# Expert rows packed by strips of 32 instead of by halves of 64

**Profile.** One profiled execution on the slowest core, in us unless ns is written; L12 is line 12 of the kernel. 1 busy time (PEld: TensorE's weight loads), 2 busy tenths in 40 slices (PEclk: granted clock), 3 DMA queues, 4 the chain that ended last, 5 costly groups with the idle time before them and its releaser, 6 DMA issues. The chain is left out here.

```text
span 1884.4 us, 23119 instructions
## 1 busy us (share of the span) xinstructions
PE 1780.2 (94%) x8719; PEld 916.1 (49%) x8719; DVE 577.3 (31%) x1154; ACT 309.1 (16%) x552; POOL 197.0 (10%) x309
## 2 busy tenths in 40 slices
PE   7999999899999997988799989999999999995997
PEld 4564554555566663444564445444444444442443
DVE  4301114333434354655222236111111111110565
ACT  1000001222223233322200114100000000000122
POOL 2000004200000002333100000100000000000330
PEclk9999999999999998999999998999999999998999
DMA  7012110344444529998722146899999999996342
GB/s 284 5 22 82 48 51 1 115 154 157 140 137 158 191 95 338 369 377 315 289 77 81 68 167 248 334 405 417 419 428 418 418 424 422 418 424 232 107 150 67
DMA packets 133089, 426.46 MB, mean 226 GB/s; under 512 B 24217, under 2 KB 62682, under 8 KB 120690
## 3 DMA queue, kind: packets, MB, share of 16 engines
q1 hardware_dynamic: 98242, 327.59, 45.6%
q0 software_dynamic: 19136, 66.63, 9.6%
q10 hardware_dynamic: 15600, 30.75, 4.3%
HBM read 374.14 MB, written 50.79 MB: 225 GB/s over the span
## 5 line engine op out<-in xcount | busy, mean ns | idle before, releaser
L2233 PE MATMUL psum<-arena 128*64 128x512 f32 (+1 forms) x1024 | 341.1, 595 | 1.4 <-DVE arena L2327 1.4
L902 PE MATMUL psum<-arena 128*128 128x384 f32 (+1 forms) x768 | 253.9, 476 | 3.9 <-ACT arena L933 3.9
L2233 PEld LDWEIGHTS psum<-arena 128*64 128x64 f32 (+1 forms) x1024 | 129.0, 163 | 179.1 <-issue 177.3
L902 PEld LDWEIGHTS psum<-arena 128*128 128x128 f32 x768 | 139.6, 191 | 77.5 <-issue 5.8
L2272 PE MATMUL psum<-arena 128*64 128x512 f32 (+1 forms) x512 | 171.7, 603 | 1.0 <-DVE arena L2341 1.0
L2272 PEld LDWEIGHTS psum<-arena 128*64 128x64 f32 (+1 forms) x512 | 66.6, 165 | 103.1 <-issue 103.1
L2592 PE MATMUL psum<-arena 128*128 128x512 f32 x256 | 113.7, 602 | 1.4 <-DVE arena L2618 1.4
L1692 PE MATMUL psum<-arena 128*128 128x512 f32 x256 | 113.0, 596 | 1.6 <-PEq L1513 1.6
L317 PE MATMUL psum<-arena 128*128 128x512 f32 x256 | 112.8, 598 | 0.0
L2327 DVE TENSOR_TENSOR arena<-psum,g_moe_rows 128x1024 f32<-128x1024 f32 x24 | 29.4, 1224 | 252.0 <-PE psum L2227 252.0
L2592 PEld LDWEIGHTS psum<-arena 128*128 128x128 f32 x256 | 48.8, 193 | 60.1 <-issue 60.1
(11 more groups left out here) (301 smaller groups left out, 1864.3 us busy)
## 6 DMA issues: line engine op xcount, KB each, us to landing
arena<-in_w_exp_gate SPq DMA_DIRECT2D x32, 2048.0 KB, 13.5
arena<-in_w_exp_up SPq DMA_DIRECT2D x32, 2048.0 KB, 14.1
arena<-in_w_exp_down SPq DMA_DIRECT2D x32, 2048.0 KB, 10.5
arena<-in_cache_v POOLq DMA_DIRECT2D x128, 256.0 KB, 9.1
arena<-in_cache_k SPq DMA_DIRECT2D x124, 256.0 KB, 9.5
arena<-in_w_in SPq DMA_DIRECT2D x24, 1024.0 KB, 6.1
moe_out<-arena ACTq DMA_DIRECT2D x24, 512.0 KB, 11.8
arena<-in_w_in SPq DMA_DIRECT2D x5, 2048.0 KB, 19.9
```

What stands on the lines that cost most here:

```text
L902: done = mm(c.bank[7][:, 0:b - a], WG[blk % 2][:, k, q * P:(q + 1) * P], HT[p // NCOL][:, k, :], start=(k == 0), stop=(k == KD - 1))
L2233: last = mm(out[rows_, :], XT[:, u % 2, k, rows_], c.ring_tile(LOAD[kind, u, r])[:, k, :], start=(k == 0), stop=(k == KD - 1))
```

**Starting point.**

| what | value |
|---|---|
| median time (2 runs, 1880.15 to 1880.64) | 1880.39 us |
| span of the profiled execution (the profiler's own clock; no other time is recorded for it) | 1884.4 us |
| TensorE (PE) busy | 1780.2 us, 94% |
| TensorE weight loads (PEld, overlap PE) | 916.1 us, 49% |
| VectorE (DVE) busy | 577.3 us, 31% |
| ScalarE (ACT) busy | 309.1 us, 16% |
| HBM traffic | 374.14 MB read, 50.79 MB written |

**Computes.**

```python
def hier_moe(h, ...):                 # h: (T, 1024)
...
    def run_block(args):              # 128 rows of one expert
        xi, e = args
        return (jax.nn.silu(xi @ w_g[e]) * (xi @ w_u[e])) @ w_d[e]   # (1024,512), (1024,512), (512,1024)
...
    out = jnp.zeros((T + 1, D), jnp.float32).at[slot_tok].add(yb.astype(jnp.float32) * slot_w[:, None])
```

**Patch.** The 22 units now hold 32 experts as follows: five experts have a unit of their own (128 slots); fourteen have a unit with 96 slots of their own, and the last 32 slots of two such units together hold one more expert (seven of these, 64 slots in all); six share three units by halves. A unit's strips are given by a list of (rank, first slot, slot behind the last). An expert with 96 slots appears in it twice, with 64 and with 32 rows, so a contraction step of such a unit is three products, of 64, 32 and 32 rows. Weights are still loaded once for each expert; a weight tile that two units read keeps its buffer until the second has read it, and the ring's plan gives a load the buffer whose last reader is earliest. The slot arithmetic on VectorE gains the cases of the new layout, and the overflow area grows from 20 to 25 blocks.

```diff
-NSINGLE = 16
-NPAIRED = (NE - NSINGLE) // 2
-NUNIT = NSINGLE + NPAIRED
+STRIP = 32
+HALF = P // 2
+NFULL, NTHREE, NSPLIT, NHALF = 5, 14, 7, 6
+NUNIT = NFULL + NTHREE + NHALF // 2
+FIRST_SPLIT = NFULL + NTHREE
+FIRST_HALF = FIRST_SPLIT + NSPLIT
 GROUP = 5
-NOVER = 20
+NOVER = 25
...
+def unit_plan():
+
+    full = [[(r, ((r, 0, P),))] for r in range(NFULL)]
+    split = []
+    for i in range(NSPLIT):
+        split.append([])
+        for b in (NFULL + 2 * i, NFULL + 2 * i + 1):
+            split[i].append((b, ((b, 0, HALF), (b, HALF, 3 * STRIP),
+                                 (FIRST_SPLIT + i, 3 * STRIP, P))))
+    half = [[(FIRST_SPLIT + j, ((FIRST_HALF + j, 0, HALF), (FIRST_HALF + NHALF // 2 + j, HALF, P)))]
+            for j in range(NHALF // 2)]
+    kinds = {"full": iter(full), "split": iter(split), "half": iter(half)}
+    order = ("full full half split split full half split split split full full split split half").split()
+    return [unit for kind in order for unit in next(kinds[kind])]
...
+def ring_plan():
+
+    steps = [("gate", 0), ("up", 0)]
+    for u in range(NUNIT):
+        steps += [("gate", u + 1), ("down", u), ("up", u + 1)]
+    steps = [(kind, u) for kind, u in steps if u < NUNIT]
+    last = {(kind, r): u for kind, u in steps for r in ranks_of(u)}
...
+    for kind, u in steps:
+        for r in ranks_of(u):
+            if (kind, r) in stream:
+                continue
+            s = free.index(min(free))
...
+            free[s] = steps.index((kind, last[kind, r]))
...
             def slot_free(i):
-                kind, u, _ = STREAM[i - RING]
-                sp.wait_ge(used[kind], u + 1)
+                kind, r = STREAM[i]
+                sp.wait_ge(used[kind], LAST_USE[kind, r] + 1)
...
-                ranks = UNITS[u][1]
-                n = P // len(ranks)
-                return [(r, slice(j * n, j * n + n)) for j, r in enumerate(ranks)]
+                return [(r, slice(a, b)) for r, a, b in UNITS[u][1]]
...
                 for k in ks:
                     for r, rows_ in strips(u):
-                        last = mm(out[rows_, :], XT[:, u % 2, k, rows_], c.ring_tile(LOAD[kind, u, r])[:, k, :],
+                        last = mm(out[rows_, :], XT[:, u % 2, k, rows_], c.ring_tile(LOAD[kind, r])[:, k, :],
                                   start=(k == 0), stop=(k == KD - 1))
```

More of the change, by code:

```diff
@@ L1772, with ranks_of, ring_at @@
+UNITS = unit_plan()
+def ranks_of(u):
+    return list(dict.fromkeys(r for r, _, _ in UNITS[u][1]))
 RING = 7
 RING_AT = T_AT - RING * WBLK
[L1774 to L1780, removed]
+def ring_at(s):
+    return RING_AT + (s + 4) % RING * WBLK
+def ring_plan():
[4 more added lines that the diff above has]
+    last = {(kind, r): u for kind, u in steps for r in ranks_of(u)}
+    stream, slot, before = [], [], []
+    free, holds = [-1] * RING, [None] * RING
+    for kind, u in steps:
[3 more added lines that the diff above has]
+            s = free.index(min(free))
+            before.append(holds[s])
+            holds[s] = len(stream)
+            free[s] = steps.index((kind, last[kind, r]))
+            stream.append((kind, r))
+            slot.append(s)
+    behind = sorted((s for s in range(RING) if ring_at(s) > RING_AT), key=lambda s: free[s])[:2]
+    return stream, slot, before, last, [(s, holds[s]) for s in behind]
@@ L1781, with nth_in_slot @@
+STREAM, SLOT, BEFORE, LAST_USE, BEHIND = ring_plan()
 NLOAD = len(STREAM)
+LOAD = {x: i for i, x in enumerate(STREAM)}
 FIXED = 5
 MOE_AT = W_AT
-def ring_at(i):
-    return RING_AT + (i + 4) % RING * WBLK
+def nth_in_slot(i):
+    return SLOT[:i + 1].count(SLOT[i])
+GATE_AT = [ring_at(s) for s, _ in BEHIND]
+SPARE = [RING_AT + n * WBLK for n in range(RING) if RING_AT + n * WBLK not in GATE_AT]
+LAST_AT = [a for a in SPARE[1:] if a + WBLK in SPARE][-1]
 def moe_weights(c):
@@ L1796, in tile @@
     def tile(i):
-        return view(c, ring_at(i), KF, D) if STREAM[i][0] == "down" else view(c, ring_at(i), KD, FF)
+        at = ring_at(SLOT[i])
+        return view(c, at, KF, D) if STREAM[i][0] == "down" else view(c, at, KD, FF)
     def load(eng, i):
-        kind, _, r = STREAM[i]
+        kind, r = STREAM[i]
         w, n = src[kind]
@@ L1803, in load @@
         eng.dma_start(tile(i), w[bass.ds(e * n, n), :].rearrange("(p k) n -> p k n", p=P)
-                      ).then_inc(c.ring_in[i % RING], 16)
+                      ).then_inc(c.ring_in[SLOT[i]], 16)
     c.load_expert, c.ring_tile = load, tile
@@ L1829, in stage_route @@
     extra, cum, over = take(NE), take(NE), take(NOVER + 1)
+    split, halved, second = take(NE), take(NE), take(NE)
     more, step8 = take(NE, NEG), take(NEG)
@@ L1832, in stage_route @@
     step_no = take(NOVER)
-    pick = take(NOVER, NE)
+    pick = GT.rearrange("p a b -> p (a b)")[:, 0:NOVER * NE].rearrange("p (s e) -> p s e", e=NE)
     lane, block_at, tok = take(P), take(NB), take(NT)
@@ L1871, in stage_route @@
     c.idx = view(c, T_AT + 40, NB)
-    c.over_i = view(c, T_AT + 84, NOVER + 1).bitcast(I32)
+    c.over_i = view(c, T_AT + 88, NOVER + 1).bitcast(I32)
+    assert NB <= 48 and NOVER < 28
     step, aux = c.sem("route_step"), c.sem("route_aux")
@@ L2093, in route_dve @@
         do(v.tensor_reduce(rank, GT, AX.X, ALU.add))
-        do(v.tensor_scalar(shift, rank, float(NSINGLE + NPAIRED), -float(P * NPAIRED - HALF), ALU.is_ge, ALU.mult))
-        do(v.scalar_tensor_tensor(out=first, in0=rank, scalar=float(P), in1=shift, op0=ALU.mult, op1=ALU.add))
-        do(v.tensor_scalar(shift, rank, float(NSINGLE), -float(HALF), ALU.is_ge, ALU.mult))
+        at_split = float(P * (NFULL - 2 * FIRST_SPLIT) + 3 * STRIP)
+        do(v.tensor_scalar(split, rank, float(FIRST_SPLIT), None, ALU.is_ge))
+        do(v.tensor_scalar(halved, rank, float(FIRST_HALF), None, ALU.is_ge))
+        tt(split, split, halved, ALU.subtract)
+        do(v.tensor_scalar(first, rank, float(P), at_split, ALU.mult, ALU.add))
+        tt(shift, first, split, ALU.mult)
+        do(v.scalar_tensor_tensor(out=first, in0=rank, scalar=float(P), in1=shift, op0=ALU.mult, op1=ALU.add))
+        do(v.scalar_tensor_tensor(out=first, in0=halved, scalar=-float(P * NSPLIT), in1=first, op0=ALU.mult, op1=ALU.add))
+        do(v.tensor_scalar(shift, rank, float(FIRST_HALF + NHALF // 2), -float(P * NHALF // 2 - HALF), ALU.is_ge, ALU.mult))
+        tt(first, first, shift, ALU.add)
+        do(v.tensor_scalar(second, split, -4064.0, 4096.0, ALU.mult, ALU.add))
+        do(v.tensor_scalar(shift, rank, float(NFULL), -float(STRIP), ALU.is_ge, ALU.mult))
+        do(v.tensor_scalar(halved, rank, float(FIRST_SPLIT), -float(STRIP), ALU.is_ge, ALU.mult))
+        tt(shift, shift, halved, ALU.add)
         do(v.scalar_tensor_tensor(out=excess, in0=cnt, scalar=-float(P), in1=shift, op0=ALU.add, op1=ALU.subtract))
@@ L2109, in route_dve @@
         tt(jump, jump, first, ALU.subtract)
+        do(v.scalar_tensor_tensor(out=jump, in0=split, scalar=-float(P - STRIP), in1=jump, op0=ALU.mult, op1=ALU.add))
         do(v.tensor_scalar(shift, shift, float(P), None, ALU.add))
@@ L2116, in route_dve @@
         tt(POS, POS, FAR, ALU.add)
+        tt(TMP, place, over_tiles(second, NE), ALU.is_ge)
+        do(v.scalar_tensor_tensor(out=POS, in0=TMP, scalar=float(P - STRIP), in1=POS, op0=ALU.mult, op1=ALU.add))
         for r in range(2):
@@ L2180, in slot_free @@
             def slot_free(i):
-                kind, u, _ = STREAM[i - RING]
-                sp.wait_ge(used[kind], u + 1)
+                kind, r = STREAM[i]
+                sp.wait_ge(used[kind], LAST_USE[kind, r] + 1)
             for i in range(RING, NLOAD):
-                slot_free(i)
+                slot_free(BEFORE[i])
                 c.load_expert(sp, i)
@@ L2191, in _ @@
             for half in range(2):
-                slot_free(NLOAD + half)
+                slot_free(BEHIND[half][1])
                 sp.dma_start(c.wpg[half], c.w_ple_gate[:, :, half * 512:half * 512 + 512]).then_inc(c.final_in, 16)
@@ L2208, in strips @@
             def strips(u):
-                ranks = UNITS[u][1]
-                n = P // len(ranks)
-                return [(r, slice(j * n, j * n + n)) for j, r in enumerate(ranks)]
+                return [(r, slice(a, b)) for r, a, b in UNITS[u][1]]
             def landed(kind, u):
-                for r in UNITS[u][1]:
-                    i = LOAD[kind, u, r]
-                    pe.wait_ge(c.ring_in[i % RING], 16 * (i // RING + 1))
+                for r in ranks_of(u):
+                    i = LOAD[kind, r]
+                    pe.wait_ge(c.ring_in[SLOT[i]], 16 * nth_in_slot(i))
             def transposes(u):
@@ L2271, in down @@
                         for r, rows_ in strips(u):
-                            last = mm(y_ps[rows_, cols], ACT_T[:, k, rows_], c.ring_tile(LOAD["down", u, r])[:, k, cols],
+                            last = mm(y_ps[rows_, cols], ACT_T[:, k, rows_], c.ring_tile(LOAD["down", r])[:, k, cols],
```

(12 more changed lines are left out.)

**Outcome.** The edit cost 17.7% of the run time.

The changed kernel takes 2218.52 us (2218.09 to 2218.95, 2 runs) against 1880.39 us: 1.1774 times as long, interval [1.1732, 1.1817]. The profiled executions' spans are 2216.3 and 1884.4 us, 331.9 us apart.

The account below looks back on a forecast made before the run. It took TensorE to set the pace in the units, with the DMA engines just as full. Steps of two widths add 397 us over 14 units, two units fewer save 46, about +350: 2230 us, range 1848 to 2330.

Parts of the forecast that it names:

- the array finishes one before the other: In a 96-slot unit's step, products of 64 and 32 rows don't overlap; held somewhat likelier, +397 us over 14 units.
- slower by over 2%: Outcome for the whole kernel, given chance 0.55, beside 0.34 for within 2% and 0.11 for faster by over 2%.
- the units bound the time, at TensorE's pace: Inside the units TensorE is busy for 69.0 of 69.0 us at full clock, with the DMA engines just as full.
- two units fewer save 46 us: A unit costs 23 us, so two fewer take away 46 us if a 96-slot step costs one full-width product.
- the widths take turns, in a step of 2.07 us: In a 96-slot unit, 0.886 us for each width plus twice 0.15 us makes a step 2.07 us instead of 0.89.
- run-outs: In a 96-slot unit's step, the 0.15 us in which a product runs out, counted twice; without them 2132 us.
- The rival case: In the units, all three products overlap; 46 us go, full DMA engines return half or more: 1862 us; no separate chance.

**Why the prediction was right.**

The cause of the measured time is that products of 64 rows and products of 32 rows don't overlap in the array. With the 64 rows alone recast as two products of 32, and all else as in the changed kernel, the time fell from 2218.5 to 1866.9 us.

No row of the kernel before showed a width of 64 beside one of 32. That the array finishes one before the other was called only somewhat likelier, and "slower by over 2%" had a chance of 0.55: that this reading came out is in part luck. Given that reading, the size followed from rows.

- That the units bound the time, at TensorE's pace: right. Of the 331.9 us between the profiled executions, 330.9 lie between the first and the last instruction of the units, and TensorE was idle there for 3.2 us in either kernel.
- That two units fewer save 46 us: right. A unit costs 22.65 us by its pitch in the timeline, so 45.3 us. The sum of busy times that gave 23 us counts the overlap at the borders of groups twice: a group of products ends 0.06 to 0.17 us after the next has begun.
- That the widths take turns, in a step of 2.07 us: right in kind, a little long. The weight loads in the trace come in bunches of one width, and a step takes 1.98 us, 0.857 for each width and 0.13 for each change. The forecast put 0.886 and 0.15. A unit pays 26.75 us more; fourteen pay 374.5, where +397 was forecast.
- That the loss splits into missing overlap and run-outs: shown. Missing overlap is 0.857 x 24 x 14 = 288 us, and the other 86 us of the 374.5 are 672 changes of width at 0.13 us. Sorting the products by width, which spares 532 of the changes and brings no overlap, shortened the units by 71.35 us, 0.134 for each.
- That the mix of widths does it, and not the new units around it: the kernel before, with 64-row products split into two of 32 for one expert of each shared unit, lost 214 us in 8 units, 26.8 us each.
- The rival case, in which all products overlap and the full DMA engines give back half of the 46 us or more: it is what happens once all strips have one width. That kernel took 1866.9 us against 1886.3 for the kernel before on the same chip, 19 us less, near the 18 less that the rival named. TensorE was idle for some 15 us there, each time until an expert's weight had landed, with the DMA share at 1.00 and 422 GB/s. Behind three of these waits, of 2.4 to 3.8 us, a down product took 8.8 us at a granted clock of 0.81 instead of 7.1 at 1.00, another 5 us.

The Trainium skill (TensorEngine Tiling (Array Packing), Key Properties) says that changing the tiling mode, not just the tile, drains TensorE. The traces agree for 64 beside 32 columns: the next width's weights were loaded only some 0.8 us after the last bunch, about as long as that width's matmuls take (0.857 us), and the loss was 1.12 us a step.

The sum came out 11.5 us above the measured time, at 2230 instead of 2218.5 us. Its only term of that size is the step of 2.07 us, 0.03 us too long for each width and 0.02 for each change. The step of one full-width product, 0.89 us, was 0.03 too long as well, so the difference of 1.18 us is 0.07 above the measured one (26.75 / 24 = 1.115), or 22 us in all. Some 6 us of this error are hidden because the medians lie 338.1 us apart and the profiled executions, from which the terms are read, only 331.9, and 3 more because the units take 2 us more than this sum and start 1 us later: the closeness of 2230 is to that extent luck.

**What to carry to other kernels.**

When small products share the array, give all that are meant to overlap the same width, even if that makes more of them. Here four products of 32 cost 0.86 us a step, and 64 + 32 + 32 cost 1.98. Where two widths can't be avoided, sort by width, which here spared 0.134 us for each change, but brings no overlap back. And look at the weight loads in the timeline, not at the busy share of TensorE, which was over 99% in the units of both kernels: loads that come in bunches, with gaps as long as a product between them, are an array that is used one part at a time.

**What the runs showed of the hardware.**

Four products of 32 rows in one step ran fully abreast: the step took the 0.86 us of two products of 64, with weight loads four at a time every 0.43 us. In the kernel before, 32 recorded matmuls of 32 columns and 384 elements had cost 0.088 us each against 0.324 for full-width ones; with all strips of 32, 1792 of 512 elements cost 0.111 against 0.443.

In that kernel the DMA engines stayed at 422 GB/s and a share of 1.00 over the 370 us in which TensorE waited 14.7 us for weights, where the kernel before drew 421 GB/s at the same share without TensorE waiting. A share of 1.00 thus stood both for a supply that just kept up and for one that fell short; TensorE's waits told the two apart.
